# Pairs of tokens in 4-byte words through the convolution, with the second projection's weights cast beforehand

**Profile.** How to read it: one execution, slowest core, us unless ns; L and a number is a source line. 1 busy time by engine, 2 the same in 40 slices (tenths; PEclk the granted TensorE clock), 3 DMA queues, 4 the chain that set the end, 5 groups by cost and what they waited for, 6 DMA issues and landing times.

```text
span 2741.5 us, 46452 instructions; the slowest of 8 cores (2732.7 to 2741.5 us)
## 1 busy us (share of the span) xinstructions
PE 2606.8 (95%) x18125; PEld 1244.1 (45%) x18125; DVE 1493.6 (54%) x2305; ACT 799.5 (29%) x1134; POOL 395.7 (14%) x364
## 2 busy tenths in 40 slices
PE   4999999999988999999999999999999799999997
PEld 1444444444543444444444444444455344444443
DVE  3876444345866654334577754443667576443355
ACT  3443111122435522111344321121322553211123
POOL 2320000000445200000033200000015630000000
PEclk8999999999999999999999999999999999999998
DMA  9229923040324703213040696224013452303003
GB/s 199 52 32 142 114 35 62 5 94 6 91 108 95 106 2 61 32 31 49 1 62 1 101 124 97 29 34 83 16 44 116 108 84 41 53 11 62 1 17 111
DMA packets 103781, 171.96 MB, mean 63 GB/s; under 512 B 26672, under 2 KB 68528, under 8 KB 98352
## 3 DMA queue, kind: packets, MB, share of 16 engines
q0 software_dynamic: 71808, 143.34, 31.3%
q1 hardware_dynamic: 31760, 25.65, 3.7%
HBM read 268.75 MB, written 30.91 MB: 109 GB/s over the span
## 4 chain that ended last, share of the span: by engine, by line
PE 84%; DVE 8%; issue 4%; DMA 2%; ACT 1%; DVEq 0%; POOL 0%; ACTq 0%; POOLq 0%
PE psum L699 77%; PE psum L931 4%; DVE A L1245 2%; PE psum L888 2%; DVE A L1254 1%; DMA ring<-c_w_pw 1%; DMA work<-wsTs 1%; DVE ring L1533 1%; DVE work L1347 0%; DVE work L1468 0%; DVE X L1254 0%; ACT work L1011 0%; DVE A L1352 0%; DVE A L1368 0%; PE psum L685 0%
## 5 line engine op out<-in xcount | busy, mean ns | idle before, releaser
L699 PE MATMUL psum<-A,ring 128*128 128x512 bf16 (+1 forms) x7808 | 1416.7, 342 | 24.0 <-DVE work L1347 6.4
L699 PEld LDWEIGHTS psum<-A,ring 128*128 128x128 bf16 x7808 | 648.1, 98 | 750.0 <-issue 45.8
L699 PE MATMUL psum<-work,ring 128*128 128x512 bf16 (+1 forms) x5120 | 928.7, 343 | 0.0
L1011 ACT ACTIVATE work<-psum 128x512 f32<-128x512 f32 x528 | 315.0, 597 | 1376.8 <-PE psum L699 1355.1
L1266 DVE TENSOR_TENSOR X<-psum,X 128x512 f32<-128x512 f32 x660 | 452.3, 689 | 456.8 <-PE psum L699 399.4
L1294 DVE TENSOR_TENSOR work<-psum,work 128x512 bf16<-128x512 f32 x528 | 362.1, 691 | 546.0 <-ACT work L1011 545.5
L699 PEld LDWEIGHTS psum<-work,ring 128*128 128x128 bf16 x5120 | 432.1, 98 | 484.6 <-issue 2.3
L1254 DVE SCALAR_TENSOR_TENSOR A<-X,pcols_sb,n_rt 128x512 bf16<-128x512 f32 x256 | 206.2, 829 | 12.4 <-ACT n_rt L996 12.4
L454 POOL DMA_DIRECT2D ring<-ffn_w x48 | 42.7, 892 | 1027.4 <-PE psum L699 895.2
L983 ACT ACTIVATE A<-X 128x2048 bf16<-128x2048 f32 (+1 forms) x81 | 140.2, 1760 | 44.1 <-DMA X<-xT 29.1
L931 PE MATMUL psum<-A,ring 128*128 128x512 bf16 x512 | 119.0, 392 | 24.9 <-DMA ring<-c_w_pw 17.3
(11 more groups left out here) (133 smaller groups left out, 976.2 us busy)
## 6 DMA issues: line engine op xcount, KB each, us to landing
ring<-ffn_w POOLq DMA_DIRECT2D x32, 1024.0 KB, 16.6
ring<-ffn_w POOLq DMA_DIRECT2D x16, 2048.0 KB, 17.0
work<-cwb POOLq DMA_DIRECT2D x32, 1024.0 KB, 5.2
cwb<-cw POOLq DMA_DIRECT2D x16, 1024.0 KB, 70.5
ring<-c_w_pw POOLq DMA_DIRECT2D x6, 2048.0 KB, 16.7
yT<-X SPq DMA_DIRECT2D x8, 1024.0 KB, 4.2
ring<-ab_w_in POOLq DMA_DIRECT2D x6, 1024.0 KB, 13.8
X<-xT SPq DMA_DIRECT2D x3, 2048.0 KB, 25.3
```

Of the source, the lines that this page charges most:

```text
L699: ins = PE.e.matmul(out, lhsT=lhs(k), rhs=rhs(k), start=(k == 0), stop=(k == 7), skip_group_check=True)
L1011: ACT.e.activation(out=rbs[n % 2], in_=psum[:, banks.of["h", l, q, ti, j], :], func=AF.Relu).then_inc(*relued.up((l, q, ti, j)))
```

**Old kernel.**

| what | value |
|---|---|
| time, median of 3 runs | 2745.83 us (2744.57 to 2790.1) |
| the profiled execution's own time | 2742.67 us |
| its span on the slowest core | 2741.5 us |
| TensorE busy | 2606.8 us, 95% |
| VectorE busy | 1493.6 us, 54% |
| ScalarE busy | 799.5 us, 29% |
| GpSimd busy | 395.7 us, 14% |

**Reference program.**

```python
def causal_dwconv(g, hist, w_dw, b_dw):          # width 31, hist: 30 rows
    ext = jnp.concatenate([hist.astype(g.dtype), g], axis=1)
    y = lax.conv_general_dilated(ext, w_dw[:, None, :].astype(g.dtype), window_strides=(1,),
                                 padding='VALID', dimension_numbers=('NWC', 'WIO', 'NWC'),
                                 feature_group_count=D_CONV)
    return y + b_dw.astype(g.dtype), ext[:, -CONV_HIST:]
...
def conformer_conv_layer(x, hist, g_norm, w_pw1, w_dw, b_dw, ln_g, ln_b, w_pw2):
    h = rmsnorm(x, g_norm)
    z = h @ w_pw1                                                        # (B, L, 2*D_CONV)
    glu = z[..., :D_CONV] * jax.nn.sigmoid(z[..., D_CONV:])
    c, new_hist = causal_dwconv(glu, hist, w_dw, b_dw)
    c = jax.nn.silu(layernorm(c, ln_g, ln_b))
    return x + c @ w_pw2, new_hist
...
def sqrelu_ffn(x, g_norm, w1, w2):
    h = rmsnorm(x, g_norm)
    return x + jnp.square(jax.nn.relu(h @ w1)) @ w2
```

**Change tried.** The normed inputs of the convolution layers are written with token t beside token t+256 of a tile, so that two bf16 values make a 4-byte word, and the transposes ahead of the convolution move words. The buffer of transposed blocks gets extra columns, which ScalarE fills with copies of block edges (before, GpSimd carried one edge from half to half); the sample states come from the host in the paired order, and the transposes back undo the pairing. The two convolution runs of a step become one of 128 matmuls. The second projection's weights are cast to bf16 in DRAM beforehand, behind the cast of the convolution's weights, and loaded from there; that load is now issued at the head of step 14's work, ahead of that step's convolution weights. The centring of the last tile is spread over two tiles' adds, and two multiplications by its root go from GpSimd to VectorE. In layer 2 the first tile's gate goes ahead of its pooling on VectorE, and the final norm takes tile 3 before tile 4 (before, tile 4 first; the same for the squares, the root and the store).

```diff
+    pw2b_d = nc.dram_tensor("pw2b", [2, D, D], BF16, kind="Internal").ap()
     cwb_d = nc.dram_tensor("cwb", [2, NM, 128, 32, 2, 64], BF16, kind="Internal").ap()
...
-    glT = [wview(3200 * j, [50, 32], BF16) for j in range(2)]
-    cw = [wview(o, [32, 2, 64], BF16) for o in (6400, 40960)]
-    es = [wview(14592 + 1024 * j, [NSEQ, 32], BF16) for j in range(2)]
+    glT = [wview(3456 * j, [32, 54], BF16) for j in range(2)]
+    glW = [wview(3456 * j, [32, 27], F32).bitcast(I32) for j in range(2)]
+    cw = [wview(o, [32, 2, 64], BF16) for o in (6912, 40960)]
+    es = [wview(o, [8, 32, 2], BF16) for o in (52224, 15616)]
+    esW = [wview(o, [8, 32], F32).bitcast(I32) for o in (52224, 15616)]
     st01 = wview(16640, [NM, NSEQ, 2], BF16)
...
     glnat = [wview(o, [512], BF16) for o in (32512, 49152)]
+    glnatW = [wview(o, [256], F32).bitcast(I32) for o in (32512, 49152)]
     sg = [wview(o, [512], F32) for o in (33536, 50176)]
...
     fix = gl_s[:, 0:2, :].rearrange("p a t -> p (a t)").rearrange("p (m s) -> p m s", s=NSEQ)
-    cvb_s, sqb_s = (es[j].rearrange("p s t -> p (s t)").rearrange("p (c t) -> p c t", t=NS) for j in range(2))
+    cvb_s, sqb_s = (es[j].rearrange("p a t y -> p (a t y)").rearrange("p (c t) -> p c t", t=NS) for j in range(2))
...
-    BY_DVE = {(l, h, 0, g) for l in (1, 3) for h in range(2) for g in (0, 2)}
+    BY_DVE = {(l, h, x, g) for l in (1, 3) for h, x in ((0, 0), (1, 0), (1, 1)) for g in (0, 2)}
...
+        POOL.e.dma_start(out=pw2b_d[l // 2], in_=w_pw2_d[l // 2]).then_inc(*d_pw2b.up(l, 16))
+
     def load_cw(l, s):
...
             h, m = s // 8, s % 8
-            if h:
-                POOL.wait_ge(*conv.at((l, s - 2)))
-                POOL.wait_ge(*edge.at((l, m)))
-                POOL.e.tensor_copy(glT[s % 2][:, 1, :], last[:, m, :]).then_inc(*edged.up((l, m)))
+            if s == 14:
+                POOL.wait_ge(*silued.at((l, 0, 7)))
+                POOL.wait_ge(*d_pw2b.at(l))
+                POOL.e.dma_start(out=rview(PW2(l), 0, 8, D), in_=pw2b_d[l // 2].rearrange("(kc p) n -> p kc n", p=128)
+                                 ).then_inc(*d_pw2.up(l, 16))
             if s > 1:
...
                     load_es(l, m + 2)
-                POOL.wait_ge(*tin.at((l, s, 1)))
-                POOL.e.tensor_copy(last[:, m, :], glT[s % 2][:, 33, :]).then_inc(*edge.up((l, m)))
             if s in (12, 13):
                 pool_times(l, 0, 0, 2 * (s - 12) + 1)
-            if s == 14:
-                POOL.wait_ge(*silued.at((l, 0, 7)))
-                POOL.e.dma_start(out=rview(PW2(l), 0, 8, D), in_=w_pw2_d[l // 2].rearrange("(kc p) n -> p kc n", p=128)
-                                 ).then_inc(*d_pw2.up(l, 16))
             if s in (14, 15):
...
         pool_times(l, 1, 0, 3)
-        for g in range(4):
-            pool_times(l, 1, 1, g)
+        pool_times(l, 1, 1, 1)
+        pool_times(l, 1, 1, 3)
         POOL.wait_ge(*silued.at((l, 2, 7)))
...
         if l == DEPTH - 1:
+            pe_norm_whole(("y", l, 3))
             pe_norm_whole(("y", l, 4))
-            pe_norm_whole(("y", l, 3))
...
-        def convolve(s, part):
+        def convolve(s):
             h, m = s // 8, s % 8
-            g, w, n = glT[s % 2], cw[s % 2], 48 if h == 0 else 32
-            if part == 0:
-                for bank in range(3, 7):
-                    pe_take(("cv", l, s, bank), tout, (l, s), bank)
-                PE.wait_ge(*d_cw[s % 2].at((l, s)))
-                PE.wait_ge(*tin.at((l, s, 1)))
-                PE.wait_ge(*(edged.at((l, m)) if h else zeroed.at((l, s % 2))))
-            for q in range(8 * part, 8 * part + 8):
+            g, w, n = glT[s % 2], cw[s % 2], 3 if h == 0 else 2
+            for bank in range(3, 7):
+                pe_take(("cv", l, s, bank), tout, (l, s), bank)
+            PE.wait_ge(*d_cw[s % 2].at((l, s)))
+            PE.wait_ge(*tin.at((l, s, 1)))
+            PE.wait_ge(*edged.at((l, s)))
+            if h == 0:
+                PE.wait_ge(*zeroed.at((l, s % 2)))
+                PE.wait_ge(*tin.at((l, m, "s")))
+            for q in range(16):
                 for shift in range(2):
-                    width = 32 if shift else n
                     for i in range(2):
                         for j in range(2):
-                            rows, to = slice(64 * i, 64 * i + 64), slice(64 * j, 64 * j + 64)
-                            ins = PE.e.matmul(psum[to, 3 + 2 * i + part, 64 * (q % 8):64 * (q % 8) + width], lhsT=w[rows, 2 * q + j, shift, :],
-                                              rhs=g[rows, 2 - shift:2 - shift + width, 2 * q + j], start=(q % 8 == 0 and not shift),
+                            rows, cols = slice(64 * i, 64 * i + 64), slice(64 * (q % 8), 64 * (q % 8) + (32 if shift else 16 * n))
+                            to = psum[64 * j:64 * j + 64, 3 + 2 * i + q // 8, cols].rearrange("p (x e) -> p x e", e=16)
+                            blocks = g[rows, 2 * q + j, :].rearrange("p (x e) -> p x e", e=18)
+                            ins = PE.e.matmul(to, lhsT=w[rows, 2 * q + j, shift, :],
+                                              rhs=blocks[:, 0:2, 0:16] if shift else blocks[:, 0:n, 2:18], start=(q % 8 == 0 and not shift),
                                               stop=(q % 8 == 7 and shift == 1), skip_group_check=True)
-            if part == 1:
-                ins.then_inc(*conv.up((l, s)))
+            ins.then_inc(*conv.up((l, s)))
...
                     mm8(psum[:, b, :], lambda k: w[:, k, :], lambda k: at(t)[:, k, :]).then_inc(*acc.up((l, s, x)))
-                    if s and x:
-                        convolve(s - 1, 1 - j)
+                    if s and x and j:
+                        convolve(s - 1)
             if s == 1:
...
             group(0, o, (n + o) % 3)
-            if 1 <= o < 3:
-                convolve(15, o - 1)
+            if o == 1:
+                convolve(15)
             if o == 7:
...
         if l == DEPTH - 1:
-            for t in (4, 3):
+            for t in (3, 4):
                 act_squares(("y", l, t), 0)
                 act_squares(("y", l, t), 1)
-            for t in (4, 3):
+            for t in (3, 4):
                 act_root(("y", l, t))
...
+        def first_edges(s):
+
+            h, m, g = s // 8, s % 8, glT[s % 2]
+            if s > 1:
+                ACT.wait_ge(*conv.at((l, s - 2)))
+            ACT.wait_ge(*tin.at((l, s, 0)))
+            if h:
+                ACT.wait_ge(*edge.at((l, m)))
+                ACT.e.activation(out=g[:, :, 0], in_=last[:, m, :], func=AF.Copy).then_inc(*edged.up((l, s, "half")))
+            ACT.e.activation(out=g[:, :, 1:19:17], in_=g[:, :, 16:18], func=AF.Copy).then_inc(*edged.up((l, s, "tile")))
+
+        def own_edges(s):
+
+            h, m, g = s // 8, s % 8, glT[s % 2]
+            ACT.wait_ge(*tin.at((l, s, 1)))
+            if not h:
+                ACT.e.activation(out=last[:, m, :], in_=g[:, :, 35], func=AF.Copy).then_inc(*edge.up((l, m)))
+            ACT.e.activation(out=g[:, :, 19], in_=g[:, :, 34], func=AF.Copy).then_inc(*edged.up((l, s)))
+
         def mean_square(h, x):
...
         for s in range(16):
+            if s:
+                own_edges(s - 1)
             sigmoid(s, 0)
...
                 square(s - 2)
+            first_edges(s)
             sigmoid(s, 1)
...
                     silu((s - 12) // 3, 4 * ((s - 12) % 3) + c)
+        own_edges(15)
         square(14)
...
             out = x
+        if key[0] == "c" and key[2] < 4:
+            out, x, r = out.rearrange("p (t y) -> p t y", y=2), x.rearrange("p (y t) -> p t y", y=2), r.rearrange("p (y t) -> p t y", y=2)
         DVE.wait_ge(*rooted.at(key))
...
                     dve_add(pacc, ("p", l, T - 1, o), T - 1)
+            if T == 0 and l:
+                dve_ab_gate(l, T)
             dve_ab_pooled(l, T)
...
                 gate_constant()
-            if T < 4:
+            if T < 4 and (T or not l):
                 dve_ab_gate(l, T)
...
             DVE.wait_ge(*glu.at((l, "s")))
-            DVE.e.tensor_copy(e[:, :, 28:32], gl_s[:, m, :].rearrange("p (s j) -> p s j", j=4)).then_inc(*csamp.up((l, "new", m)))
+            DVE.e.tensor_copy(e[:, :, 28:32, :].rearrange("p a j y -> p a y j"),
+                              gl_s[:, m, :].rearrange("p (a y j) -> p a y j", y=2, j=4)).then_inc(*csamp.up((l, "new", m)))
             DVE.wait_ge(*csamp.at((l, "new", m)))
...
                 DVE.wait_ge(*conv.at((l, m - 2)))
-            DVE.e.transpose(out=g[:, 34:50, :], in_=e).then_inc(*tin.up((l, m, "s")))
+            DVE.e.transpose(out=glW[m % 2][:, :, 19:27].rearrange("p c a -> p a c"), in_=esW[m % 2]).then_inc(*tin.up((l, m, "s")))
...
             if h and x:
-                DVE.e.tensor_tensor(out=gl[:, m, :], in0=psum[:, b, 512 - HIST:512], in1=sg[x][:, 512 - HIST:512], op=ALU.mult
+                DVE.e.tensor_tensor(out=gl[:, m, :], in0=psum[:, b, 513 - 2 * HIST:512:2], in1=sg[x][:, 513 - 2 * HIST:512:2], op=ALU.mult
```

(32 more changed lines are left out.)

**Predicted.** TensorE was taken to bound the kernel almost everywhere. Two layers give 2 x (5 + 1.5 + 6.5) = 26 us, the last norm about 4, gating and centring some 2: 32 us off 2745.8, so 2714 us, range 2694 to 2734.

**After the run.** Run time stayed within half a per cent, up by 0.3%.

The changed kernel takes 2749.9 us (2749.1 to 2754.2), a ratio of 1.003 to the kernel before, 95% interval 1.0016 to 1.0044: slower by 0.3%, where 2714 us was forecast.

A forecast was written before the change was run, and what follows sets the result against it.

The forecast's parts named there:

- One run saves its switches: Convolution steps: one run per step instead of two saves about 0.1 us of switching each, 1.5 us per layer.
- The matmuls cost the same, since their columns do: Convolution matmuls on TensorE: the columns streamed are unchanged, so no gain was counted for them.
- Transposes of words take 0.4 us, and VectorE gains 12 us a layer: Vector transposes: 711 ns becomes about 0.4 us, freeing some 12 us of VectorE and 5 us of TensorE idle per layer.
- The second projection's load: Weights load issued near 829.4: 11 us less waiting, 4 to 5 us given back by convolution weights, net 6.5 per layer.
- Gate ahead of pooling gives a little: Layer 2's first tile: gating ahead of pooling, together with the spread centring, gives some 2 us.
- The last norm, 4 us: End of the kernel: the last norm in the new order ends about 4 us sooner.
- The strongest way to the other side: ScalarE edge copies and interleaved norm reads add 1 us per step; over 32 steps with the queued load, 2755 us.

**Why the prediction was wrong.**

**The main cause.** The change put each step's two runs of 64 small matmuls into one of 128, and that costs 22 to 27 us, more than the whole loss of about 8 us. It does so with either way of reading. With the run cut in two again, and nothing else changed, the kernel took 2731.1 instead of 2749.9 us, and the two convolution stages shrank from 498.8 to 474.5 us. In the old kernel, merging alone raised the median core from 2735.2 to 2762.3 us; with reads of neighbouring elements it raised it from 2726.4 to 2749.8 us, and the stages from 476.4 to 503.0 us. What the merged run brings in the traces is stops: in the changed kernel TensorE stood up to 3.1 us with no engine or load to wait for, 20.1 us in all ahead of the convolution (2.4 in the old kernel, 6.4 with the run cut in two), and its granted clock in the steps, 1.00 before, fell in most 20 us stretches, as low as 0.69. All stops of 0.4 us or longer lie multiples of 256 TensorE instructions apart, in every kernel traced. That a supply of instructions in blocks of 256 is what fails there is read from these places; it was not tried apart from the merging, and how the cost divides between the stops and the lower clock behind them is not settled.

**One run saves its switches, 1.5 us a layer.** This step failed, and it is the one that turned the sign: where two runs became one, the stage measured +12 to +13 us a layer. No row stood behind the 0.1 us a switch.

**The matmuls cost the same, since their columns do.** This failed the other way. They took half: 44.7 us busy instead of 78.3. The old reads took one element in 32, 64 bytes apart; the new ones take blocks of 16 neighbours. Changing only the address of the read in the old kernel gave 45.8 us and 11.1 us off the two stages, less than the 32.5 us of busy time, since other waits stayed or grew: those without a releaser from 2.4 to 8.8 us, and 14.9 us for the load of the second projection's weights. This unforeseen gain hid part of the merged run's cost. The Trainium skill, SBUF — State Buffer, section Door 1: The DMA port swizzle, says that SBUF has cache lines of 16 bytes and that each access to a new line pays a penalty; the 45.8 against 78.3 us bear it out.

**Transposes of words take 0.4 us, and VectorE gains 12 us a layer.** This failed: 683 ns for 256 words, 711 ns for 512 halves, so VectorE's total did not move. Half the elements was no measure of the time; a row for this form did not exist in the kernel before, and the 5 us of TensorE's idle time hung on it. With two runs and fast reads in both, the changed kernel's stages take 474.5 us and the old kernel's 476.4 (472.6 and 477.3 in the mean of six cores): the word transposes, the edge copies and the early load together gave 2 to 5 us, where 23 were forecast.

**The second projection's load.** The mechanism was right. It was issued at 830.99 us (829.4 forecast), landed after 13.0 us (10.4 forecast), and was no longer waited for; and the convolution weights behind it came late by 4.0 and 3.2 us, as forecast. What was missing is that the edge copies on ScalarE stand behind the silus: 8.0 us in four waits. Together the two took back 15.3 us of the 17.3 us that the two waits for the load had cost. With two runs, and the convolution's weights issued ahead of the second projection's, the stages fell by a further 11.1 us, to 463.4, and the kernel to 2721.6 us.

**Gate ahead of pooling gives a little.** Wrong in sign: TensorE waits there for the pooled values. The stretch from layer 1's MLP to layer 2's second tile grew by 3.8 us, and with the gate put back behind the pooling it shrank by 3.4.

**The last norm, 4 us.** Right: 4.6 us sooner, from the last MLP's start to the end of the kernel.

**The strongest way to the other side** named edge copies and interleaved norm reads, 1 us a step. The norm's reads cost next to nothing (1418 ns against 1406 in the steps), the copies 8.0 us in all. The true one, the merged run, had been booked as a gain.

**What to carry to other kernels.**

Ask of small matmuls how far apart their moving operand's elements lie before asking how many columns they have; and keep runs of them short, with long matmuls in between: one run of 128, each with its weight load, lost 22 to 27 us against two of 64, whether it passed in about 2.5 us or in 1.2. Time such a merging before booking its saved switches. A load moved ahead of another in the same queue takes its time from it: put the one that is wanted first in front. A transpose of words should be timed in its own layout before its halved element count is booked.

**What the runs showed of the hardware that was not expected.**

- Stops of TensorE without any releaser, those of 0.4 us or longer, came at multiples of 256 of its instructions from one another in every kernel here, and their length differed with the instructions around them. Over the cores of a kernel they add up ahead of the convolution to 1.6 to 2.5 us in runs of 64 with slow reads, 7.2 to 10.6 us in runs of 64 with fast reads, 9.5 to 16.1 us in runs of 128 with slow reads, and 18 to 28 us in runs of 128 with fast reads (up to 3.8 us each in the slowest core's trace).
- After the 2.36 us stop at 704 us, seven of the following weight loads came 0.43 us apart, the pace of the 1.2 GHz level, before the 2.4 GHz pace returned. In the old kernel a 2.39 us wait for VectorE at 804.6 us was followed by the full pace. The Trainium skill, TensorE: Matmul & The Clock Gate, Part 1, says that the clock is set by how busy TensorE has been recently; yet TensorE was busy all 20 us from 680 to 700 us in the changed kernel, and 18.7 us from 780 to 800 us in the old one, so what made the difference stays open.
- 256 words transposed in SBUF to columns 108 bytes apart took 683 ns, the same as 512 words from PSUM to neighbouring columns (679 ns). Whether the scattered write or the form itself costs this was not tried.
